# Second layer's two mixers: input projections in slot pairs of 512 columns by half the rows, one PSUM bank per block of tokens

## What was changed

For the first 10 slots of columns of each mixer, two slots of 1024 rows x 256 columns become two of 512 rows x 512 columns: first the upper four row blocks, then the lower four. Two banks are open at once over the pair, one for each token block, each filled by matmuls of 512 columns. ScalarE drains one bank with one instruction of 512 columns. The column for the decay input (`ga`) and the last slots stay as they were. The starts of both mixers are reordered, since row groups 0 and 1 of the norm now use the first slot and groups 2 and 3 the second; VectorE splits the second slot of the even mixer whole, ahead of norm groups 2 and 3.

```diff
+    pair = []
+    def pair_rows(i, w, src, tbs=range(TB)):
+        for tb in tbs:
+            for k in (2 * i, 2 * i + 1):
+                mm = three(pair[tb][0][:, :], [x[:, k, tb * P:(tb + 1) * P] for x in src],
+                           [by_turns(p[:, k % 4, :]) for p in w], k == 0, k == KD - 1)
+        return mm
+    def half_of_pair(stage, i, name, j, src, between=None):
+        w = slot(name, j, 512, 4)
+        if i % 2 == 0:
+            open_pair(stage, i)
+        for tb in range(TB):
+            if tb and between:
+                between()
+            for r in (2 * (i % 2), 2 * (i % 2) + 1):
+                mm = pair_rows(r, w, src, (tb,))
+            if i % 2:
+                close_pair(mm, tb)
+        free_slot()
...
-            w = slot("even", 0)
-            bank = open_("even", 0)
-            rows_of(4, 0, bank, outs_N(bank), w, normed[4])
+            w = slot("even", 0, 512, 4)
+            open_pair("even", 0)
+            pair_rows(0, w, normed[4])
             drained("peer", 2, 3)
             for i in range(2, 4):
                 norm_T(4, h, i)
-            for i in range(1, 4):
-                mm = rows_of(4, i, bank, outs_N(bank), w, normed[4])
+            pair_rows(1, w, normed[4])
+            free_slot()
+            w = slot("even", 1, 512, 4)
+            for i in range(2, 4):
+                drained("norm4", i)
+                for tb in range(TB):
+                    mm = pair_rows(i, w, normed[4], (tb,))
...
-                drained("odd", 4 + hd)
+                drained("odd", 4 + 2 * (hd // 2), 5 + 2 * (hd // 2))
                 bank = open_("gstate", 2 * hd)
...
 (ScalarE)
+                if i < PAIRED:
+                    drain(A(dst[:, i % 2, :], bank[:, :], ACT.Copy, scale=root[:, i % 2:i % 2 + 1]), "even", i)
+                    return
...
+            odd_drain(5)
             odd_hi(7)
...
 (VectorE)
             norm_lo(4, 1)
-            split_lo(BEFORE + 1, 0)
+            split_lo(BEFORE + 1)
             for i in range(2, 4):
                 norm_lo(4, i)
-            split_lo(BEFORE + 1, 1)
```

More of the change, by code:

```diff
@@ L166 @@
          + [("pq", 1), ("spread3", 1), ("pq", 3), ("keys", 4), ("pq", 3)] + peer_turns()
-         + [("norm4", 4), ("even", 6), ("sbT", 4), ("even", 1), ("sbz0", 4), ("even", 3), ("sbR0", 4), ("retT", 4), ("sbz1", 4),
+         + [("norm4", 4), ("even", 6), ("sbT", 4), ("even", 2), ("sbz0", 4), ("even", 2), ("sbR0", 4), ("retT", 4), ("sbz1", 4),
             ("even", 1), ("rscore", 3), ("", 5), ("rscore", 1), ("even", 1), ("rout", 1), ("", 5), ("rout", 1), ("", 2),
@@ L171 @@
          + residual_turns("res2", 5, "up0")
-         + [("up0", 1), ("spread5", 1), ("up0", 20), ("res3", 4), ("norm6", 2), ("odd", 1), ("norm6", 2), ("ga", 1), ("odd", 1), ("spread6", 1),
+         + [("up0", 1), ("spread5", 1), ("up0", 20), ("res3", 4), ("norm6", 2), ("odd", 2), ("norm6", 2), ("ga", 1), ("spread6", 1),
             ("gx", 2), ("odd", 2), ("cum", 4), ("dec", 1), ("odd", 2), ("glaT", 4)]
-         + 4 * [("gscore", 2), ("gstate", 2), ("odd", 1), ("gout", 2)] + [("odd", 2), ("gT", 2), ("res4", 1), ("gT", 2)]
+         + 2 * [("gscore", 2), ("gstate", 2), ("odd", 2), ("gout", 2), ("gscore", 2), ("gstate", 2), ("", 2), ("gout", 2)] + [("odd", 2), ("gT", 2), ("res4", 1), ("gT", 2)]
          + residual_turns("res4", 7, "up1", 1)
@@ L180 @@
 TURNED = (2, 3, 5, 7)
+PAIRED = 10
 PIECES = [1, 1, 4, 4, 1, 4, 2, 4]
@@ L718, in chunk, with open_pair, close_pair @@
                 free_slot()
+            pair = []
[5 more added lines that the diff above has]
+                return mm
+            def open_pair(stage, i):
+                pair[:] = [(open_(stage, i + tb), cur["b"]) for tb in range(TB)]
+            def close_pair(ins, tb):
+                cur["b"] = pair[tb][1]
+                close(ins)
+            def half_of_pair(stage, i, name, j, src, between=None):
[10 more added lines that the diff above has]
+                free_slot()
             xn = (xh, xl)
@@ L1109, in _ @@
                     up_half(P - 2 + j, last[j], 1, tb)
-            w = slot("even", 0)
-            bank = open_("even", 0)
-            of_even = cur["b"]
-            rows_of(4, 0, bank, outs_N(bank), w, normed[4])
+            w = slot("even", 0, 512, 4)
+            open_pair("even", 0)
+            drained("norm4", 0)
+            pair_rows(0, w, normed[4])
             drained("peer", 2, 3)
@@ L1116, in _ @@
                 norm_T(4, h, i)
-            for i in range(1, 4):
-                mm = rows_of(4, i, bank, outs_N(bank), w, normed[4])
-            cur["b"] = of_even
-            close(mm)
+            drained("norm4", 1)
+            pair_rows(1, w, normed[4])
[5 more added lines that the diff above has]
+                    mm = pair_rows(i, w, normed[4], (tb,))
+                    if i == 3:
+                        close_pair(mm, tb)
             free_slot()
@@ L1194, in stick_values @@
                 close(mm)
-            for i in range(14):
-                if i:
+            for i in range(2, 14):
+                if i < PAIRED:
+                    half_of_pair("even", i, "even", i, normed[4])
+                else:
                     chunk("even", i, "even", i, normed[4])
@@ L1252, in _ @@
             ffn(0, "res3")
[L1254 to L1257, removed]
+            w = slot("odd", 0, 512, 4)
+            open_pair("odd", 0)
+            drained("norm6", 0)
+            pair_rows(0, w, normed[6])
             drained("res3", 2, 3)
@@ L1260, in _ @@
                 norm_T(6, h, i)
[L1261 to L1268, removed]
+            drained("norm6", 1)
+            pair_rows(1, w, normed[6])
+            free_slot()
+            w = slot("odd", 1)
+            bank = open_("ga", 0)
+            of = cur["b"]
+            for i in range(4):
+                mm = rows_of(6, i, bank, outs_T(bank)[:1], w, normed[6])
             cur["b"] = of
@@ L1271, in _ @@
             free_slot()
-            for i in range(2, 4):
-                mm = rows_of(6, i, ga, outs_T(ga)[:1], w_ga, normed[6])
-            cur["b"] = of_ga
-            close(mm)
-            free_slot()
             def odd(i, between=None):
+                if i < PAIRED:
+                    half_of_pair("odd", i, "odd", 1 + i, normed[6], between)
+                    return
                 w = slot("odd", 1 + i)
@@ L1303, in _ @@
             pe.wait_ge(S("weights_hi"), n + 1)
-            w_hi, w_lo = [w.rearrange("p (k n) -> p k n", k=KD) for w in (whi[:, n % HIGH, :], wlo[:, n % LOW, :])]
-            bank = open_("odd", 1)
-            of = cur["b"]
+            w_hi, w_lo = [w.rearrange("p (k n) -> p k n", k=4) for w in (whi[:, n % HIGH, :], wlo[:, n % LOW, :])]
             x_hi, x_lo = normed[6]
-            for k in range(KD):
-                freeing(pe.matmul(bank[:, 0:T], x_hi[:, k, 0:P], by_turns(w_hi[:, k, :]), start=(k == 0), stop=False))
-                pe.matmul(bank[:, 0:T], x_lo[:, k, 0:P], by_turns(w_hi[:, k, :]), start=False, stop=False)
+            for k in range(4, KD):
+                freeing(pe.matmul(pair[0][0][:, :], x_hi[:, k, 0:P], by_turns(w_hi[:, k - 4, :]), start=False, stop=False))
+                pe.matmul(pair[0][0][:, :], x_lo[:, k, 0:P], by_turns(w_hi[:, k - 4, :]), start=False, stop=False)
             pe.wait_ge(S("weights_split"), n + 1)
-            for k in range(KD):
-                pe.matmul(bank[:, 0:T], x_hi[:, k, 0:P], by_turns(w_lo[:, k, :]), start=False, stop=(k == KD - 1))
+            for k in range(4, KD):
+                mm = pe.matmul(pair[0][0][:, :], x_hi[:, k, 0:P], by_turns(w_lo[:, k - 4, :]), start=False, stop=(k == KD - 1))
+            close_pair(mm, 0)
             spread_roots(6)
-            mm = product(bank[:, T:2 * T], (w_hi, w_lo), normed[6], 1)
-            cur["b"] = of
-            close(mm)
+            for i in range(2, 4):
+                mm = pair_rows(i, (w_hi, w_lo), normed[6], (1,))
+            close_pair(mm, 1)
             free_slot()
@@ L1842, in _ @@
             even(8)
-            even_out(6)
             def softplus(grp, n):
@@ L1849, in softplus @@
                 a(A(sbA[:, :, :], sbA[:, :, :], ACT.Exp, scale=-1.0))
+                if grp == 0:
+                    even_out(6)
                 even(n)
@@ L1923, in odd_drain @@
                 bank = full("odd", i)
+                if i < PAIRED:
+                    drain(A(ov[i // 2][:, i % 2, :], bank[:, :], ACT.Silu if i >= 8 else ACT.Copy, scale=root[:, i % 2:i % 2 + 1]), "odd", i)
+                    return
                 by_token(lambda tb: ov[i // 2][:, tb, (i % 2) * T:(i % 2 + 1) * T], bank, ACT.Silu if i >= 8 else ACT.Copy, "odd", i)
             odd_hi(2)
+            odd_hi(3)
             rooted(6)
             odd_drain(0)
-            odd_hi(3)
             for tb in range(TB):
@@ L1935, in _ @@
             odd_hi(4)
+            odd_hi(5)
             odd_drain(2)
-            odd_hi(5)
```

(37 more changed lines are left out.)

## The program it belongs to

```python
def even_mixer(hn, w_in, q_gain, k_gain, ret_gain, w_out):
    s = hn.shape[1]
    p = hn @ w_in                     # (256 x 1024) @ (1024 x 3584)
    sb_q, sb_k, sb_v, r_q, r_k, r_v, r_g = jnp.split(p, cuts, axis=-1)
    ...
# odd mixer: hn @ w_in with w_in 1024 x 3088, split into q, k (512 each), v, gate (1024 each) and a
# low-rank decay input of 16; gated linear attention over chunks of 64
```

## Baseline

| | us |
|---|---|
| median of 3 runs (range) | 1611.25 (1610.43 to 1612.64) |
| profiled execution | 1611.35 |
| its span | 1609.4 |
| PE busy | 1588.6 (99%) |
| DVE busy | 1257.0 (78%) |
| ACT busy | 964.9 (60%) |
| chain that ended last | PE 81%, DVE 14%, ACT 2% |

### Its profile

The page is one execution under the profiler, slowest core; times in us unless marked ns, Lnnn a source line. Parts: engine busy times, 40 slices in busy tenths (PEclk is TensorE's granted clock), DMA queues, the critical chain, the costliest instruction groups (busy, mean ns, idle before and its releaser), DMA issues.

```text
span 1609.4 us, 30357 instructions
## 1 busy us (share of the span) xinstructions
PE 1588.6 (99%) x11922; PEld 1505.1 (94%) x11922; DVE 1257.0 (78%) x1950; ACT 964.9 (60%) x1244; POOL 243.6 (15%) x333
## 2 busy tenths in 40 slices
PE   8999999999999999999999999999999999999999
PEld 8999999999999999988888888999999888899997
DVE  6975567999999778777777777887899565779974
ACT  7886665545555777655555555786655457565542
POOL 0000000002676777510111100000000000100000
PEclk9999999999999999999999999999999999999999
DMA  8435354777555566788878876633555554345653
GB/s 316 158 135 196 115 187 133 229 231 228 178 195 179 202 210 210 267 261 253 253 253 251 256 257 237 231 132 134 195 199 208 191 178 155 125 168 207 209 190 125
DMA packets 73805, 323.41 MB, mean 201 GB/s; under 512 B 8663, under 2 KB 9047, under 8 KB 55744
## 3 DMA queue, kind: packets, MB, share of 16 engines
q1 hardware_dynamic: 58736, 285.18, 52.3%
q0 software_dynamic: 5568, 19.38, 3.7%
q10 hardware_dynamic: 9360, 16.92, 2.8%
HBM read 303.62 MB, written 17.83 MB: 200 GB/s over the span
## 4 chain that ended last, share of the span: by engine, by line
PE 81%; DVE 14%; ACT 2%; DMA 1%; issue 1%; ACTq 0%; SPq 0%; DVEq 0%
PE bank L656 14%; PE bank L658 14%; PE bank L657 14%; PE bank L1067 7%; PE bank L1069 7%; PE bank L1068 7%; DVE lo_u L2447 4%; PE bank L998 4%; PE bank L1002 4%; PE bank L1001 4%; DVE wlo L2059 2%; DVE oh L2460 2%; PE bank L1010 1%; DMA aside<-a_out 1%; DVE pos L2344 1%
## 5 line engine op out<-in xcount | busy, mean ns | idle before, releaser
L1709 ACT ACTIVATE hi_u<-raw_u 128x1024 fp32r<-128x1024 f32 x256 | 271.7, 1062 | 232.0 <-PE bank L1067 143.6
L2059 DVE TENSOR_TENSOR wlo<-raw,whi 128x2048 fp32r<-128x2048 f32 (+1 forms) x142 | 314.9, 2217 | 81.2 <-PE bank L656 69.6
L1471 ACT ACTIVATE whi<-raw 128x2048 fp32r<-128x2048 f32 x137 | 263.7, 1925 | 74.6 <-PE bank L656 67.4
L998 PE MATMUL bank<-xh,hi_u 128*128 128x256 f32 x1024 | 287.2, 280 | 5.3 <-DVE lo_u L2447 4.3
L1002 PE MATMUL bank<-xh,lo_u 128*128 128x256 f32 x1024 | 281.6, 275 | 0.0
L1001 PE MATMUL bank<-xl,hi_u 128*128 128x256 f32 x1024 | 281.6, 275 | 0.0
L2447 DVE TENSOR_TENSOR lo_u<-raw_u,hi_u 128x1024 fp32r<-128x1024 f32 x192 | 238.1, 1240 | 37.2 <-PE bank L998 26.1
L656 PE MATMUL bank<-nh,whi 128*128 128x256 f32 x904 | 250.0, 277 | 0.5 <-DVE wlo L2059 0.3
L658 PE MATMUL bank<-nh,wlo 128*128 128x256 f32 x904 | 248.6, 275 | 0.0
L657 PE MATMUL bank<-nl,whi 128*128 128x256 f32 x904 | 248.6, 275 | 0.0
L998 PEld LDWEIGHTS bank<-xh,hi_u 128*128 128x128 f32 x1024 | 196.3, 192 | 10.7 <-issue 5.0
(11 more groups left out here) (452 smaller groups left out, 3440.7 us busy)
## 6 DMA issues: line engine op xcount, KB each, us to landing
raw<-in_weights SPq DMA_DIRECT2D x138, 1024.0 KB, 4.8
raw_u<-in_experts SPq DMA_DIRECT2D x256, 512.0 KB, 4.2
aside<-a_out ACTq DMA_DIRECT2D x64, 256.0 KB, 3.4
a_in<-aside POOLq DMA_DIRECT2D x64, 256.0 KB, 3.8
const<-in_const SPq DMA_DIRECT2D x1, 1409.0 KB, 9.1
const<-in_const POOLq DMA_DIRECT2D x1, 1409.0 KB, 9.3
h<-in_x SPq DMA_DIRECT2D x2, 512.0 KB, 5.0
raw<-in_weights SPq DMA_DIRECT2D x2, 512.0 KB, 7.7
```

The source lines that it names most:

```text
L998: mm = pe.matmul(out, w[0][:, kp], x_hi, start=(k == 0), stop=False)
L1471: a(A(whi[:, n % HIGH, :], raw[:, n % RAW, :], ACT.Copy), S("weights_hi"))
L1709: a(A(hi_u[:, u % HIGH_U, :], raw_u[:, u % RAW_U, :], ACT.Copy), S("unit_high"))
L2059: v(V.tensor_tensor(wlo[:, n % LOW, place], raw[:, n % RAW, place], whi[:, n % HIGH, place].bitcast(F32), ALU.subtract), S("weights_split" ...
```

## Expected

The prediction took TensorE's instruction stream to bound both stretches where the change acts. Its terms summed as 1611.25 - 3.7 (fewer, wider matmuls) - 1.2 (shorter waits at the starts) = 1606.3 us, range 1603.5 to 1610.

## Timing with the edit

Slower: a run takes 0.60% more time than it did.

| | before | after |
|---|---|---|
| median, us (6 runs each) | 1610.84 | 1620.26 |
| range, us | 1609.62 to 1612.64 | 1619.57 to 1622.20 |
| ratio after to before | | 1.0060 (95%: 1.0049 to 1.0072) |
| span of the profiled execution, us | 1609.4 | 1617.4 |

A forecast was written before the change was run, and what follows sets the result against it.

The forecast's parts named there:

- the overlap of the later results with the rest: Both mixers: paired results come up to a slot later, but no consumer was seen within that slack; no cost counted.
- The forecast's own way to a slower end: Later results hold back VectorE or TensorE's gated attention, about 1 us at some eight places, near 1614 us; slower: 0.06.
- 480 wide matmuls save 3.7 us: TensorE, both mixers: each wide matmul replaces two narrow ones and saves 7.8 ns; 3.7 us in all, all on the path.
- 1.2 us come back from the waits at the starts: Mixer starts: row groups with twice the columns give TensorE work while it waits for VectorE; 1.2 of 2.6 us back.

## Afterwards

### Why the prediction was wrong

**The main cause.** The two banks of a pair are opened together, and in the round of eight banks the second bank of the second odd pair is the one that holds the second result of the first pair. Its drain stood in ScalarE's order behind the softplus of the decay, which itself waits for products that TensorE makes after that result. TensorE waited 6.3 us for it. During the wait the granted clock fell to its lower level, and 14 matmuls behind it took 6.1 instead of 3.0 us. Together 9.4 us. That this equals the whole loss in the medians is in part chance: in the traces the shorter stream of wide matmuls gave 1.5 us back in the odd mixer, and the even mixer took 1.8 us more. With that one drain moved ahead of the softplus, and all pairs kept, the kernel took 1612.35 us instead of 1620.26; with the wait alone put into the kernel before the change, 1619.33 instead of 1610.69; with the wait filled by matmuls that nobody reads, 1618.00 instead of 1620.26, which gives back the clock's part.

**The step that failed** is the overlap of the later results with the rest: the prediction said that results come out in pairs, up to a slot later, and that it saw "no consumer within that slack", and so put their cost at nothing. They cost 9.4 us at one place. The prediction asked who reads a result, and not who gets its bank next. The drain of the odd mixer's second result ended at 1333.8 us in the kernel before as well, 6.4 us after the gate products; nobody minded, since its bank had no taker so early. The new bank round gave it one. Opening both banks at once made it longer: the second is first written 12 matmuls after the first, so opening it only then would have left about 3.7 of the 6.3 us (an estimate, 12 x 0.216 us less; no run tried it). The forecast's own way to a slower end, near 1614 us, named late results that hold back VectorE's rotary step, and two drained banks where the attention heads had needed one, at about 1 us in some eight places. At the heads no such wait came; one rotary step does wait 1.3 us. The long wait and the clock behind it were in neither. Reading the round of banks beside ScalarE's order would have shown it.

**480 wide matmuls save 3.7 us.** True as a length of the stream: matmuls of 512 columns start 215.8 ns apart, two of 256 take 223.6. It became time only where TensorE was not held by another chain. In the odd mixer, once the drain was moved, 1.5 us of 1.9 showed in the trace (296.1 against 297.6 us). In the even mixer nothing did. With the drain moved and all pairs kept, the whole kernel was still 1.7 us slower than before, not faster, and of these 1.7 us the stretches in the trace hold only 0.3.

**1.2 us come back from the waits at the starts.** They did not: TensorE waited 2.6 us there before the change and 3.0 after (1.0 and 0.6 in the even mixer, 0.8 and 0.6 in the odd one). The waits for the low parts of the activations shrank from 2.3 to 1.6 us, and those for the low parts of the weights grew from 0.3 to 1.4. And the term left out what the longer row groups do to the even mixer. The first row group's products now take 2.6 instead of 1.3 us, and in TensorE's order they stand ahead of the transposes that ScalarE's and VectorE's chain starts from. The transposes began 7.6 us after the first residual addition of the block (1008.32 - 1000.73) instead of 6.3 (1008.62 - 1002.28), and the whole chain with them: its last head-norm scalings, for which TensorE waits 1.5 us, started 1.2 us later by the same mark (1039.48 - 1000.73 against 1039.88 - 1002.28). That stretch grew from 102.5 to 104.3 us; with the drain moved and the transposes put ahead of half of these products it took 103.0. So the head start of TensorE over a chain of the other engines, small enough to show as no wait before, was what the mixer lived on: a TensorE 1.9 us quicker only waits for it. The last 0.5 us of the stretch were not tested apart. The trace puts them at the rotary step that waits 1.3 us, because its result is now drained behind the Exp of the softplus; no run puts that drain back ahead of it.

**The range** (1603.5 to 1610.0) allowed for small waits only. A single wait of several microseconds on the engine that bounds the kernel, and the clock behind it, lay outside it.

### What to carry to other kernels

When buffers are handed out in a fixed round, a change that takes two at once needs the question "whose buffer was this, and where in its engine's order is it released", beside the question who reads the result. On TensorE, busy 99% of the span here, a long wait can cost more than itself, since the clock may fall during it; here 6.3 us cost 9.4. A stretch without waits isn't proof that its engine alone sets it: shorten the stream by 2 us and a second chain, hidden right behind, may hold it at the old length.

### What the runs showed of the hardware

The granted clock, as a mean over the span of the profile before, was 1.00. In the changed kernel, with TensorE idle from about 1327.8 us, it fell to 0.50 near 1329.9, some 2.1 us later; where the wait alone was put into the old kernel, TensorE was idle from about 1326.4 us and the clock fell near 1329.5, some 3.2 us later (a mean of 0.88 from 1328 to 1330). After work resumed, it stayed low for 6.1 us in the changed kernel and for 3.4 us where the wait alone was put into the old kernel, both under back-to-back matmuls, so the same kind of wait had two prices (3.1 and 1.7 us). Matmuls whose results nobody reads held it up: with 26 of them in the wait it stayed at 1.00 throughout. The Trainium skill, "TensorE: Matmul & The Clock Gate", section "What's actually happening", describes two states of the clock gate, 1.2 and 2.4 GHz; the windows here show 0.50 and 1.00 and nothing between but for windows that a change falls into.
